# A mixture-of-experts layer: another order of the experts, with two small ones behind each of eight or more blocks

## The edit

The rule that turns an expert's rank into its place is another one. Experts with 8 or more blocks (LONG) are counted in `threes`. Large experts get the places 0, 3, 6, ... as long as there are such, and every second place from then on; the small ones, the smallest first, get the places between. The value is rounded to a whole number by adding and taking away a large constant. Nothing else of the program changes.

```diff
+LONG = 8
...
+    threes, by_three, by_two = (m.sb("r_" + n, [P, 1]) for n in "threes by_three by_two".split())
+    some_long, short = (m.sb("r_" + n, [P, NE]) for n in "some_long short".split())
...
-            link(ts(last_[:, :], used[:, :], 2.0, -1.0, ALU.mult, ALU.add))
+            link(ts(some_long[:, :], nblk[:, :], LONG - 0.5, None, ALU.is_gt))
+            link(red(threes[:, :], some_long[:, :], AX, ALU.add))
+            link(ts(by_three[:, :], used[:, :], 1.5, -0.5, ALU.mult, ALU.add))
+            link(stt(by_two[:, :], used[:, :], 2.0, threes[:, :], ALU.mult, ALU.subtract))
+            link(ts(by_two[:, :], by_two[:, :], -1.0, None, ALU.add))
             column(nblk_col[:, :], nblk[:, :])
 
             dve.wait_ge(sorted_, 1)
             nth = m.bank(3, NE)
-            link(stt(key[:, :], nth, -2.0, last_[:, :].to_broadcast([P, NE]), ALU.mult, ALU.add))
-            link(stt(pos[:, :], nth, 2.0, key[:, :], ALU.mult, ALU.min))
+            ts(short[:, :], nth, -1.5, by_three[:, :], ALU.mult, ALU.add)
+            ts(key[:, :], nth, -2.0, by_two[:, :], ALU.mult, ALU.add)
+            link(ts(pos[:, :], nth, 2.0, threes[:, :], ALU.mult, ALU.add))
+            link(tt(short[:, :], short[:, :], key[:, :], ALU.max))
+            link(stt(pos[:, :], nth, 3.0, pos[:, :], ALU.mult, ALU.min))
+            link(tt(pos[:, :], pos[:, :], short[:, :], ALU.min))
+            link(ts(pos[:, :], pos[:, :], -0.25, None, ALU.add))
+            link(ts(pos[:, :], pos[:, :], EXACT, None, ALU.add))
+            link(ts(pos[:, :], pos[:, :], -EXACT, None, ALU.add))
             column(pos_col[:, :], pos[:, :])
```

## What the kernel has to compute

```python
def block_ffn(args):
    xb, e = args
    return (jax.nn.silu(xb @ w_gate[e]) * (xb @ w_up[e])) @ w_down[e]
...
    y = yb.reshape(n_blocks * EXPERT_BLOCK, d)[dest] * g_s[:, None]
    return jnp.zeros((n_tok, d), y.dtype).at[tok_s].add(y)
```

## The kernel as it stood

| What | Before |
|---|---|
| time, median of 3 runs (lowest to highest) | 1764.46 us (1758.61 to 1767.66) |
| the profiled execution: its time, its span | 1766.71 us, 1764.9 us |
| experts stage, first weight copy to last output product, from the span's start | 1193.8 to 1695.7 us |
| PE busy in the span | 1517.9 us (86%) |
| granted PE clock, 1300 to 1350 us; 1600 to 1650 us | 1.00; 0.86 |
| PE busy, 1300 to 1350 us; 1600 to 1650 us | 49.46 us; 38.50 us |
| DMA, 1300 to 1350 us; 1600 to 1650 us | 169 GB/s; 395 GB/s |

### Its profile

One profiled execution on the slowest core, in us unless ns is written; L12 is line 12 of the kernel. 1 busy time (PEld: TensorE's weight loads), 2 busy tenths in 40 slices (PEclk: granted clock), 3 DMA queues, 4 the chain that ended last, 5 costly groups with the idle time before them and its releaser, 6 DMA issues. The chain is left out here.

```text
span 1764.9 us, 47258 instructions
## 1 busy us (share of the span) xinstructions
PE 1517.9 (86%) x19436; PEld 1104.0 (63%) x19436; DVE 931.3 (53%) x1856; ACT 686.2 (39%) x1580; POOL 179.3 (10%) x261
## 2 busy tenths in 40 slices
PE   5799998999968899979998798838999999985748
PEld 2588785779867888846666576725555555543423
DVE  5798743241135556559998656752323333344327
ACT  4544421112243554447667534413133334323310
POOL 0000100000044354200000000000000000000020
PEclk9899998999968999989999899958999999998879
DMA  9322415540233343230110054249185689999967
GB/s 353 119 70 80 129 45 194 189 162 7 87 112 100 109 135 114 72 123 19 48 38 18 20 185 149 93 170 358 52 324 211 237 314 387 398 395 398 393 216 294
DMA packets 150812, 305.33 MB, mean 173 GB/s; under 512 B 10718, under 2 KB 53294, under 8 KB 147250
## 3 DMA queue, kind: packets, MB, share of 16 engines
q1 hardware_dynamic: 128722, 244.94, 38.5%
q0 software_dynamic: 10336, 46.67, 7.4%
q10 hardware_dynamic: 11520, 10.49, 1.9%
HBM read 256.40 MB, written 45.66 MB: 171 GB/s over the span
## 5 line engine op out<-in xcount | busy, mean ns | idle before, releaser
L2668 PE MATMUL psum<-now_hidden,i_xm 128*32 128x256 f32 x4992 | 297.3, 390 | 47.4 <-DVE now_hidden L2761 41.6
L2668 PEld LDWEIGHTS psum<-now_hidden,i_xm 128*32 128x32 f32 x4992 | 159.7, 112 | 177.5 <-DVE now_hidden L2761 54.2
L2680 PE MATMUL psum<-now_down,i_hT 128*32 128x256 f32 x2464 | 147.3, 379 | 3.1 <-ACT now_down L2725 3.1
L2761 DVE COPY now_hidden<-raw_hidden 128x1024 f32 x168 | 103.0, 686 | 68.2 <-DMA raw_hidden<-in_w_up 42.8
L2771 DVE TENSOR_TENSOR i_h<-i_silu,psum 128x128 f32<-128x128 f32 x78 | 22.2, 285 | 210.2 <-ACT i_silu L2718 210.2
L2710 ACT ACTIVATE i_xm<-psum,modT 128x128 f32<-128x128 f32 x163 | 63.5, 458 | 176.9 <-issue 147.9
L2680 PEld LDWEIGHTS psum<-now_down,i_hT 128*32 128x32 f32 x2464 | 81.0, 110 | 55.9 <-ACT now_down L2725 5.1
L1906 PE MATMUL psum<-dkT,f_qT 64*128 64x512 f32 (+1 forms) x384 | 89.3, 570 | 23.7 <-ACT f_E L1957 21.2
L121 PE MATMUL psum<-hT_head,wm_head 128*128 128x512 f32 (+1 forms) x256 | 96.9, 378 | 11.2 <-DVE hT_rest L410 6.9
L1957 ACT ACTIVATE f_E<-psum,f_mx 128x1280 f32<-128x1280 f32 (+2 forms) x96 | 92.1, 968 | 14.0 <-DVE f_mx L2016 13.7
L121 PE MATMUL psum<-hT_head,wm_rest 128*128 128x512 f32 (+1 forms) x256 | 95.1, 372 | 0.0
(11 more groups left out here) (362 smaller groups left out, 2969.5 us busy)
## 6 DMA issues: line engine op xcount, KB each, us to landing
raw_hidden<-in_w_gate SPq DMA_DIRECT2D x22, 2048.0 KB, 19.2
raw_hidden<-in_w_up SPq DMA_DIRECT2D x22, 2048.0 KB, 24.0
raw_down<-in_w_down SPq DMA_DIRECT2D x22, 2048.0 KB, 18.3
wa_late<-in_w_ada POOLq DMA_DIRECT2D x16, 1024.0 KB, 5.5
yb<-i_y ACTq DMA_DIRECT2D x80, 128.0 KB, 7.6
wa<-in_w_ada SPq DMA_DIRECT2D x8, 1024.0 KB, 13.4
wt<-in_w_in SPq DMA_DIRECT2D x4, 2048.0 KB, 8.5
wm<-in_w_in SPq DMA_DIRECT2D x12, 512.0 KB, 4.0
```

Source lines behind the costliest of these rows:

```text
L2668: last = nc.tensor.matmul(by_blocks(hidden_bank(s)[j * SUB:(j + 1) * SUB, :]), xm[u][:, k, s * SUB:(s + 1) * SUB], columns_of(now["hidden" ...
L2680: last = nc.tensor.matmul(down_bank(s)[j * SUB:(j + 1) * SUB, :], hT[s % 2][:, k * SUB:(k + 1) * SUB], now["down"][:, k, j * WIDE:(j + 1) ...
L2761: nc.vector.tensor_copy(now["hidden"][:, :, k, :], slot("hidden", place, k)).then_inc(copied["hidden"], 1)
```

## Forecast, written ahead of the run

TensorE's matmuls were taken to bound large experts, weight loads the tail. Waits of 35 us, less 4 left, 15 new and 2 for routing, gave 14 us, plus 3 for the clock: 17 us gained, 1747 us, between 1736 and 1759.

## On the chip

Change in run time: +0.51%.

| | Before | After |
|---|---|---|
| time, median of 20 runs | 1762.47 us | 1771.86 us |
| ratio, with its 95% interval | | 1.0051 [1.004, 1.0063] |
| profiled execution: its time, its span | 1766.71 us, 1764.9 us | 1769.45 us, 1767.7 us |
| first weight copy to end of the last output product | 501.9 us | 508.9 us |
| of that, up to the start of the last weight copy | 486.4 us | 481.2 us |

The forecast was 1747 us. The changed kernel took 0.51% more time, about 9 us. One of its 20 runs, at 7609 us, counts as slow, and the ratio leaves it out. The two profiled executions are only 2.7 us apart: in the one after, the routing begins 7.3 us sooner (1158.78 us for 1166.04, the sums that count the blocks), though nothing ahead of it was changed. So the profiles are compared from the routing on.

The account below looks back on a forecast made before the run.

Parts of the forecast that it names:

- the tail was bound by its loads: Expert stage's tail: weights set the pace; a pair of three blocks and one needs about 25 us work, 32 us loading.
- the new waits behind each pair of singles: Ahead of the next large expert: gate and up land late, 4 to 6 us lost three times, 15 us in all.
- the tail keeps nearly pace with the loads: Tail of the expert stage under the new order: of 35 us of waits for up weights, 0 to 7 us remain.
- 3 us from a TensorE clock that falls less: TensorE in the tail: its clock falls less, which perhaps gains 3 us more.
- 2.3 us for the routing arithmetic: Routing, ahead of the first load: eleven more small VectorE instructions, at most 0.22 us apart, add 2.3 us.
- The rival that the forecast named: Gate and up take 24.0 us even from an idle queue; three new waits total 45 us, ending near 1776; slower 0.05.

## Review

### Why the prediction was wrong

**The main cause of the outcome.** The change moved small experts from the tail, where TensorE waits for weights, to places behind the three largest, so that a pair of single blocks stands behind each and their weights load while the large ones are computed (in their shadow). The waits for weights did not go away; they moved. Before, VectorE's weight copies waited 35 us beyond what matmuls cause; after, 40 us: 24 us in three new waits, one behind each pair, and 16 us left in the tail. The rest of the stage stayed the same (467 us before, 469 after; 467 to 469 in all six kernels that were profiled). With 2.3 us more arithmetic in the routing, which works out the places, that is +9.3 us; measured were 1771.86 against 1762.47 us. Single profiles scatter by some 3 us, so that the close agreement is in part luck.

Two experiments show that both parts of the 40 us count. The new order ends with an expert of three blocks where the old one ended with a block alone, so that 27.7 us instead of 15.5 us pass behind the last weight copy. With only two places exchanged, so that a single block came last, the new order took 0.9987 [0.9971, 1.0004] of the time before instead of 1.0051, 11 us less; the old order with three blocks last took 1.0056 [1.0036, 1.0077], against 1.0022 with one last and the new arithmetic. And with gate and up weights loaded only by half for two of the three experts behind the pairs, the changed kernel's waits there shrank by 12.4 us, and it took 0.997 [0.9943, 0.9997], 14 us less.

**In the forecast's own terms.** It added up 35 us of waits, less 4 left in the tail, less 15 for the new ones, less 2 for the routing, and 3 us for the clock: 17 us gained. The same terms measured 35 less 16, less 24, less 2.3, and the blocks 2 us slower instead of 3 us faster: 9 us lost. The two steps that failed are those on the waits, and they have one mistake in common: each gave the weights the whole rate of 398 GB/s.

**Right: that the tail was bound by its loads, and that waits there would fall.** They went from 35 us beyond what matmuls cause to 16 us.

**Right in kind, mis-sized: the new waits behind each pair of singles.** The forecast put them at 15 us in all, from 10.5 us of transfer and an estimated 2 to 4 us of start for gate and up. They measured 8.9, 6.1 and 9.0 us, 24 us. Nothing had to be estimated: the trace of before held loads issued to an idle queue, and in the DMA view they showed this (KB each, us from issue to landing), in windows at 1270 and 1401 us:

```profile
raw_hidden<-in_w_up SPq DMA_DIRECT2D x1, 2048.0 KB, 17.6
...
raw_hidden<-in_w_up SPq DMA_DIRECT2D x1, 2048.0 KB, 14.8
```

The changed kernel's loads ahead of its experts of 11 and 9 blocks, in windows at 1268 and 1354 us, landed in the same times:

```profile
raw_hidden<-in_w_up SPq DMA_DIRECT2D x1, 2048.0 KB, 17.4
...
raw_hidden<-in_w_up SPq DMA_DIRECT2D x1, 2048.0 KB, 14.7
```

The start was not what was short (by an estimate in the last section it was 2.0 to 2.4 us). While gate and up were under way, 4.19 MB, the engines moved 6.14 MB by the first landing and 5.26 MB by the second, because gathers and stores of blocks and the next transfers of the same queue ran beside them (the rows stand in the last section).

**Wrong: "the tail keeps nearly pace with the loads: of its 35 us some 0 to 7 remain".** 16 remained. The step reckoned an expert at 15.8 us, the whole 398 GB/s for the weights. But gathers and stores of the blocks share the engines: of 94.62 MB between 1430 and 1680 us at most 83.50 MB are weights, which gives about 18 us for an expert. The last two pairs of four blocks and one took 34.6 and 35.2 us (1563.72 to 1598.30 to 1633.52), where their work alone is about 30 us (22.5 and 7.2): they went at the pace of two loads. The trace of before had this pace: its pairs of three blocks and one took 35.5 and 35.1 us, where the forecast reckoned 32 us. And the step names no price for the end of the order: the three blocks behind the last load hide none, and with one block there instead 9 of the 16 us are left.

**Why a single in the shadow saves so little.** The weights of two experts fit ahead, whatever the order; the third load begins only when a buffer half is copied out. So the second single of a pair does not cost its 7.2 us but 16.1 us (1271.78 to 1287.89; 13.3 and 16.2 us in the other two pairs), nearly the 17.4 us in which gate and up land there. In the tail a single cost a load too, about 17.6 us. Moved from one place to the other, it saves the difference alone. Comparing orders with the same last expert, the new one's stage was 3.7 us (one block last) or 2.0 us (three) shorter, about as much as single profiles scatter; in the times it was 0.35% and 0.05%.

**Not borne out: 3 us from a TensorE clock that falls less.** From 1600 to 1650 us it was granted at 0.91 where it had been 0.86, as the windows view of the changed kernel shows (us, busy us and instructions of PE, PEld, DVE, ACT, POOL, the clock, DMA share, GB/s):

```profile
1600.00:1650.00 50.00, 43.87 (x696) 24.30 (x700) 20.42 (x46) 18.63 (x33) 1.87 (x2) 0.91 1.05 396
```

But the stage without its waits for weights went from 467 to 469 us (501.9 - 35 and 508.9 - 40). The blocks were no faster. What the clock gained in the tail it lost at the front: from 1183 to 1430 us, where TensorE now waits behind each pair, it was granted at 0.93 where it had been 0.96, from 1430 to 1680 us at 0.95 for 0.93, and over the whole span at 0.938 for 0.940.

**Right: 2.3 us for the routing arithmetic.** From the sum that counts the blocks to the one that makes the list of experts 6.77 us passed instead of 4.46 us; with the new arithmetic alone and the old order the kernel was at 1.0022 [1.0, 1.0044].

**The rival that the forecast named** was nearer by its number, and by luck: it had 1776 us, from 24 us for gate and up out of an idle queue and 45 us of new waits. They landed in 15 to 18 us, the new waits were 24 us, and the 16 us left in the tail did the rest.

### What to carry to other kernels

Where the last stretch is bound by loads, the end is the landing of the last load plus the work left behind it: put the least work last. An order of the same pieces is priced by the waits that it leaves, followed through to the last piece at the pace that the trace shows for a load, not at the full rate of the engines; a step that works out the new order should first give back the waits of the old one. Work put into the shadow of a large piece is hidden only as far as the buffers reach ahead; beyond that its load lies bare, at its landing time from an idle queue, which the trace of the kernel before already holds.

### What the hardware showed

A pair of 2 MiB transfers issued to an idle queue landed 15 to 18 us after the first was issued, though at 398 GB/s it is 10.5 us of transfer. The DMA view of the changed kernel from the first issue to the landing shows what else moved. Ahead of the expert of 11 blocks (1269.7 to 1287.6 us):

```profile
DMA packets 3017, 6.14 MB, mean 343 GB/s; under 512 B 112, under 2 KB 624, under 8 KB 3016
...
q10 hardware_dynamic: 576, 0.52, 8.4%
q0 software_dynamic: 144, 0.52, 8.1%
```

Ahead of the expert of 9 blocks (1355.4 to 1370.7 us):

```profile
DMA packets 2340, 5.26 MB, mean 344 GB/s; under 512 B 34, under 2 KB 37, under 8 KB 2337
...
q1 hardware_dynamic: 2330, 5.22, 94.9%
```

Beside the first pair 1.04 MB of stores and gathers ran on q10 and q0, beside the second 0.01 MB. At 395 GB/s that is 2.6 us, about the 2.7 us by which the first pair landed later. Loads of the kernel before go the same way: with 1.04 MB beside them the second transfer landed 17.6 and 17.9 us after its issue (windows at 1270 and 1343 us), with 0.04 MB 14.8 us. The rest beyond the pair's 4.19 MB, about 0.9 to 1.0 MB, is on q1 (5.08 and 5.22 MB in all), from the next transfers of the same queue.

With 1 MiB each, in place of 2, the second landed 10.7 us after its issue instead of 17.4, and 8.9 us instead of 14.7, in the DMA view of the run with halved weights (windows at 1264 and 1340 us):

```profile
raw_hidden<-in_w_up SPq DMA_DIRECT2D x1, 1024.0 KB, 10.7
...
raw_hidden<-in_w_up SPq DMA_DIRECT2D x1, 1024.0 KB, 8.9
```

An estimate of what does not go by bytes: all bytes that moved up to the landing, at 395 GB/s, take 15.5 of 17.9 us and 13.3 of 15.3 us for the 2 MiB pairs, and for the 1 MiB pairs 8.5 of 11.3 us (3.35 MB) and 5.7 of 9.4 us (2.24 MB). That leaves 2.0 to 3.7 us. The Trainium skill, page "DMA: Bandwidth & Descriptors", section "Latency and other measured facts", speaks of a fixed cost of about 2 us for a DMA; the trace is near it, at or somewhat above.
